# Attention over prompt and paged cache: the four turns of a kind in one plan, with the page streams of neighbouring pairs side by side

## The chip, the cores and the metric

The kernel runs on one core of a Trainium2 chip. The metric is the device time of one execution in microseconds, here the median of three runs.

## The reference

The reference is one step of a decoder layer. Each row of `x_prompt` (1024 tokens) and `x_sample` (8 sequences of 8 new tokens, 2048 cached keys each) is normalized and projected to q, k and v of two head groups. What the change touches is the attention of both groups, for prompt and samples:

```python
def diff_attention(q, k, v, q_pos, k_pos, rel_bias, lam, subln_g, lam_init):
    ...
    s = jnp.einsum('bqhcd,bkhcd->bchqk', qf, kf) * (HEAD_DIM ** -0.5)
    ...
    p = jax.nn.softmax(s, axis=-1)
    w = p[:, 0] - lam * p[:, 1]
    o = jnp.einsum('bhqk,bkhe->bqhe', w, v.astype(jnp.float32))
    ...

def stick_breaking_attention(q, k, v, q_pos, k_pos):
    ...
    a = jnp.where(mask, jnp.exp(log_beta + suffix), 0.0)
    o = jnp.einsum('bhqk,bkhd->bqhd', a, v.astype(jnp.float32))
```

The cached keys and values of a sample lie in pages of 128 rows, 16 a sequence, found by `page_table`; the 8 new rows are a 17th page here. After the attention come the output projection, the routed experts and the last norm, none of which the change edits.

## The kernel before, in words

`step_kernel` runs stages one after another: `project`, `attention(DIFF)`, `attention(STICK)`, `sample_heads_out`, `mix_out`, `route`, `experts`, `combine`. A kind (DIFF or STICK) has four turns (`TURNS`). In turn `it` it computes one 128-wide head block of the prompt, in eight tiles of 128 rows (`PT`), and beside it the samples of one pair of sequences (`PAIR`), all heads of the kind.

Steps of the prompt tile i: `score` (q k products into a ring of three PSUM places, L818), `soft` (softmax or stick weights, VectorE and ScalarE), `out` i n (transposes of the weights, L839; with the last n the product with v, L852 or L856) and, in DIFF, `turn_out` (L863). Steps of the samples: `page` p (eight transposes of the keys of page p, two sequences by four blocks, L874, copied to `kT_page` by ScalarE for even and VectorE for odd p), `page_scores` g (L895, into `s_ps`), `weigh` (the sample weights, which need all keys of the row), `turn` g (their transposes, L908), `apply` p (the product with value page p, L923), then `rows` and `heads`.

`attention_plan` (L532) merges the prompt's steps with the sample's by planned times (`SPANS`), for one turn, and each engine runs the plan's steps that it has, in that order, in a loop of four turns. `ring_places` deals the ring's places.

SyncE does not follow the plan. In each turn (L777) it loads `near` (DIFF), q and k of the head when the last turn's scores are done, v when its last product is done (L785), and then all pages: 17 key pages, then 17 value pages into the same buffer `page_rows`. `load_page` (L757) reads two page numbers, waits (keys: `applied` of this page in the turn before, L768; values: `kT_done` of this page) and issues two DMAs of 256 KB. On the other side `page` waits until `page_loaded[p]` shows the keys, and `apply` until it shows the values:

```python
                    if half == 0:
                        sp.wait_ge(applied.sem, applied.after(it, p - D_PAGES))
                    else:
                        sp.wait_ge(kT_done.sem, kT_done.after(it, p))
                    for e in range(PAIR):
                        sp.dma_start(page_rows[0:n, p, e, :, :], src[e]).then_inc(page_loaded[p], 16)
```

## Time and profile before

| | |
|---|---|
| median of three runs | 1896.65 us (1894.92 to 1903.37) |
| the profiled execution | 1898.14 us |
| its span | 1896.3 us |
| TensorE busy | 1422.1 us, 75% |
| VectorE, ScalarE, GpSimd busy | 814.2, 729.8, 296.3 us |
| granted TensorE clock, mean | 0.856 |
| DMA | 370.28 MB, 195 GB/s over the span |

A share of the whole span averages over stages with different limits. The attention stages lie between 390 and 1110 us, and the rows further down are read there: windows (busy time of each engine in a stretch), the timeline of an engine or queue, and the lines of the code with what they waited for. "L874" is a line of the listing above.

### The profile page before, as it was taken

How to read it: one execution, taken by the hardware profiler on the slowest of the kernel's cores; microseconds unless marked ns; L12 is line 12 of the kernel's file. 1: busy time of each engine (PE TensorE's matmuls, PEld its weight loads, DVE VectorE, ACT ScalarE, POOL GpSimd, SP SyncE). 2: the span in 40 equal slices, each digit the busy share in tenths (PEclk: the TensorE clock that was granted, in tenths of full speed). 3: DMA queues.
4: the chain of work that ended last, by engine and by line, in shares of the span. 5: the costliest groups of instructions: out<-in, count | busy, mean ns of one | idle time of the engine just before them, and what ended most of it. 6: DMA issues, size and time to landing. Idle time of an engine off the chain costs nothing. (4 is left out here: it accounts for less than half of the span.)

```text
span 1896.3 us, 30154 instructions
## 1 busy us (share of the span) xinstructions
PE 1422.1 (75%) x8924; PEld 1065.5 (56%) x8924; DVE 814.2 (43%) x1117; ACT 729.8 (38%) x1109; POOL 296.3 (16%) x232
## 2 busy tenths in 40 slices
PE   7999999868878785878787838884468668677650
PEld 4777777745545453545555527674356556566530
DVE  7021122044445453556575752223445454454436
ACT  5122212144545453536354531111255455465521
POOL 1000000000000000000000000000054454554634
PEclk9999999978888887989899979886588888798875
DMA  4333232166666664666667653321587978878847
GB/s 172 91 122 111 78 100 83 50 218 208 212 210 220 219 212 153 216 219 212 218 213 220 216 183 129 132 100 55 198 284 255 320 270 289 306 259 308 279 175 299
DMA packets 233054, 370.28 MB, mean 195 GB/s; under 512 B 21223, under 2 KB 126218, under 8 KB 232970
## 3 DMA queue, kind: packets, MB, share of 16 engines
q1 hardware_dynamic: 218970, 322.23, 51.9%
q0 software_dynamic: 7200, 26.22, 3.7%
q10 hardware_dynamic: 6800, 20.98, 2.8%
q14 instruction: 63, 0.52, 0.1%
q8 instruction: 21, 0.34, 0.1%
HBM read 313.33 MB, written 56.56 MB: 195 GB/s over the span
## 5 line engine op out<-in xcount | busy, mean ns | idle before, releaser
L1866 POOL TENSOR_TENSOR w_down_split<-w_down,w_down_split 128x2048 fp32r<-128x2048 f32 x32 | 167.4, 5231 | 218.1 <-ACT w_down_split L2019 218.1
L874 PE MATMUL turns_and_scores_ps<-ident,pages 128*128 128x128 f32 (+1 forms) x1088 | 162.1, 299 | 50.4 <-DMA pages<-in_cache_s 29.8
L1901 PE MATMUL gate_up_ps<-w_gate_up_split,slot_rows_T 128*128 128x512 f32 x768 | 185.9, 398 | 13.3 <-DVE slot_rows_T L1959 12.2
L874 PEld LDWEIGHTS turns_and_scores_ps<-ident,pages 128*128 128x128 f32 (+1 forms) x1088 | 134.4, 157 | 94.4 <-issue 93.9
L1952 DVE TENSOR_TENSOR w_gate_up_split<-w_gate_up,w_gate_up_split 128x2048 fp32r<-128x2048 f32 x64 | 143.8, 2288 | 92.3 <-ACT w_gate_up_split L2013 92.3
L255 PE MATMUL proj_ps<-w_in_hi,h_T_hi 128*128 128x512 f32 x432 | 174.7, 404 | 9.4 <-DVE w_in_lo L305 9.4
L255 PE MATMUL proj_ps<-w_in_lo,h_T_hi 128*128 128x512 f32 x432 | 171.7, 397 | 0.0
L255 PE MATMUL proj_ps<-w_in_hi,h_T_lo 128*128 128x512 f32 x432 | 171.4, 397 | 0.0
L1901 PEld LDWEIGHTS gate_up_ps<-w_gate_up_split,slot_rows_T 128*128 128x128 f32 x768 | 143.6, 190 | 46.5 <-DVE slot_rows_T L1959 10.3
L2013 ACT ACTIVATE w_gate_up_split<-w_gate_up 128x2048 fp32r<-128x2048 f32 x64 | 119.4, 1915 | 72.6 <-DMA w_gate_up<-in_w_up 42.8
L350 ACT ACTIVATE proj_rows<-proj_ps,sum_squares 128x512 f32<-128x512 f32 x54 | 37.0, 688 | 279.3 <-PE proj_ps L255 261.4
L1451 PE MATMUL mix_out_ps<-w_out_split,oT_split 128*128 128x512 f32 x432 | 117.8, 438 | 32.9 <-DVE oT_split L1487 32.9
L1890 PE MATMUL slot_rows_T_ps<-ident,slot_rows 128*128 128x128 f32 x256 | 48.0, 350 | 125.4 <-DMA slot_rows<-scratch_h,slot_index 125.4
L1451 PEld LDWEIGHTS mix_out_ps<-w_out_split,oT_split 128*128 128x128 f32 x432 | 91.7, 214 | 56.9 <-DVE oT_split L1487 22.2
L825 PE MATMUL turns_and_scores_ps<-head_kT,head_qT 64*128 64x512 f32 (+3 forms) x384 | 94.2, 581 | 31.4 <-DMA head_kT<-scratch_kT 30.2
L1919 PE MATMUL expert_out_ps<-w_down_split,expert_act_T 128*128 128x512 f32 x384 | 116.6, 461 | 0.9 <-DVE expert_act_T L1964 0.9
L1890 PEld LDWEIGHTS slot_rows_T_ps<-ident,slot_rows 128*128 128x128 f32 x256 | 40.1, 182 | 133.8 <-issue 121.2
L801 POOL TENSOR_SCALAR stats<-stats 128x1 f32<-128x1 f32 x32 | 6.1, 191 | 677.8 <-ACT o_squares L1182 677.8
L1191 ACT ACTIVATE k_pages_T<-turns_and_scores_ps 128x1024 f32<-128x1024 f32 (+1 forms) x72 | 67.4, 937 | 115.5 <-PE turns_and_scores_ps L874 115.2
L1040 DVE COPY k_pages_T<-turns_and_scores_ps 128x1024 f32<-128x1024 f32 x64 | 78.3, 1223 | 70.4 <-PE turns_and_scores_ps L874 70.4
L313 DVE COPY qk_transposed<-qkT_ps 128x512 f32<-128x512 f32 x36 | 24.9, 691 | 189.0 <-PE qkT_ps L243 189.0
L255 PEld LDWEIGHTS proj_ps<-w_in_hi,h_T_hi 128*128 128x128 f32 x432 | 83.1, 192 | 28.7 <-DVE w_in_lo L305 11.9
(209 smaller groups left out, 2317.5 us busy)
## 6 DMA issues: line engine op xcount, KB each, us to landing
pages<-in_cache_d SPq DMA_DIRECT2D x256, 256.0 KB, 3.1
pages<-in_cache_s SPq DMA_DIRECT2D x256, 256.0 KB, 3.1
w_gate_up<-in_w_gate SPq DMA_DIRECT2D x32, 1024.0 KB, 8.3
w_gate_up<-in_w_up SPq DMA_DIRECT2D x32, 1024.0 KB, 11.4
w_down<-in_w_down SPq DMA_DIRECT2D x32, 1024.0 KB, 5.4
scratch_moe_out<-expert_out ACTq DMA_DIRECT2D x32, 512.0 KB, 2.6
w_in_now<-in_w_in SPq DMA_DIRECT2D x48, 256.0 KB, 4.7
x_tiles<-in_x SPq DMA_DIRECT2D x9, 512.0 KB, 8.2
```

What stands on the lines that cost most here:

```text
L255: last = pe.matmul(pj_ps[:, n % 3, :], a[:, tile, k, :], b[:, k, :], start=(k == 0 and m == 0), stop=(k == KC - 1 and m == 2))
L825: last = pe.matmul(ring[places["score", i, g]][:, u, 0:k1 - k0], qT[half(u), i * P:(i + 1) * P], kT[half(u), k0:k1], start=True, stop=True)
L874: last = pe.transpose(kT_ps[:, KIND_BLOCKS * e + b, 0:n], page_rows[0:n, p, e, b, :], t.ident[0:n, 0:n])
L1040: dve.tensor_copy(kT_page[:, g % 2, :, at:at + n], blocks_of("page", p)[:, :, 0:n])\
L1191: act.activation(kT_page[:, g % 2, :, at:at + n], blocks_of("page", p)[:, :, 0:n], ACT.Copy)\
L1451: last = pe.matmul(y_ps[:, u, c, :], oT_split[:, u, a, k, :], t.w_out_split[:, b, k, c * BANK:(c + 1) * BANK], start=(k == 0 and m == 0), ...
L1866: pool.tensor_tensor(dn_split[:, u, 1, :, :], w_dn[:, u, :, :], dn_split[:, u, 0, :, :].bitcast(F32), ALU.subtract).then_inc(dn_lo.sem, 1)
L1890: last = pe.transpose(xT_ps[:, half, k * P:(k + 1) * P], rows[:, u, (4 * half + k) * P:(4 * half + k + 1) * P], t.ident[:, :])
L1901: last = pe.matmul(gu_ps[:, u, :], xT[:, u, a, k, :], gu_split[:, u, b, k, :], start=(k == 0 and m == 0), stop=(k == KC - 1 and m == 2))
L1919: last = pe.matmul(y_ps[:, c, :], aT[:, u, a, k, :], dn_split[:, u, b, k, c * BANK:(c + 1) * BANK], start=(k == 0 and m == 0), stop=(k == ...
L1952: dve.tensor_tensor(gu_split[:, u, 1, at, :], w_gu[:, u, at, :, :].rearrange("p k c n -> p k (c n)"), gu_split[:, u, 0, at, :].bitcast(F32 ...
L2013: act.activation(gu_split[:, u, 0, at, :], w_gu[:, u, at, :, :].rearrange("p k c n -> p k (c n)"), ACT.Copy).then_inc(gu_hi.sem, 1)
```

## The change

One plan holds all four turns of a kind; the loops over turns are gone and each step carries its turn. The prompt's tiles run on across heads: scores and softmax of the next head's first tiles stand beside the last tiles of this one. The sample steps of neighbouring pairs overlap in the plan: the `page` steps of pair it+1 begin 0.08 of a turn (`LAG`) after the planned begin of this pair's `turn` and `apply` steps, and end at 0.33 of their own turn. SyncE follows the plan as well: at `apply` it p it loads the keys of page p for pair it+1, at `page` it p the values of page p; the buffer of a page is still one. The head loads stand at the scores of tile 3 of the turn before, and q, k, v, the head's output (and `near` in DIFF) have two buffers. The sample scores (`page_scores`) get a place of the ring instead of `s_ps`, the sample product has a bank of its own (`sO_ps`), STICK's last sample product is made in two parts (keys 0 to 1023, then the rest), and DIFF's reciprocal of the sums stands in `rows`. The output's store moves from ScalarE's queue to SyncE's.

```diff
-N_SOFT = 3
-N_WEIGH = {DIFF: 3, STICK: 2}
-SPANS = {DIFF: ((0.02, 0.45), (0.45, 0.53), (0.56, 1.0)), STICK: ((0.02, 0.45), (0.45, 0.53), (0.56, 1.0))}
+N_WEIGH = {DIFF: 2, STICK: 3}
+
+FIRST_KEYS, LAG, END_KEYS = 0.30, 0.08, 0.33
+WEIGH_AT, USE_AT, END_USE = 0.34, 0.42, 0.30
...
+    tiles = [(it, i) for it in range(TURNS) for i in range(PT)]
+    after = dict(zip(tiles, tiles[1:]))
+    out = scores(0, 0) + scores(0, 1) + soft(0, 0, 0) + soft(0, 0, 1) + soft(0, 0, 2)
+    for n, (it, i) in enumerate(tiles):
+        one = tiles[n + 1] if n + 1 < len(tiles) else None
+        two = tiles[n + 2] if n + 2 < len(tiles) else None
+        out += soft(*one, 0) if one else []
+        if kind == DIFF:
+            out += soft(*one, 1) if one else []
+            out += scores(*two) if two else []
+            out += turns(it, i)
+            out += [(("turn_out", *tiles[n - 1]), 3)] if n else []
+        else:
+            out += turns(it, i)
+            out += soft(*one, 1) if one else []
+            out += scores(*two) if two else []
+        out += soft(*one, 2) if one else []
+        out += product(it, i)
+        if i == 1 and it:
+            out.append((("store", it - 1), 0))
+    if kind == DIFF:
+        out.append((("turn_out", *tiles[-1]), 3))
+    return out + [(("store", TURNS - 1), 0)]
...
-    for steps, (begin, end) in zip((pages, weigh, use), SPANS[kind]):
-        of, done = sum(w for _, w in steps), 0
-        for step, w in steps:
-            timed.append((begin + (end - begin) * done / of, step))
-            done += w
+    for it in range(TURNS):
+        pages = []
+        for p in range(D_PAGES):
+            pages.append((("page", it, p), 2))
+            if p >= 2 and p % 2 == 0:
+                pages.append((("page_scores", it, p // 2 - 1), 1))
+        pages.append((("page_scores", it, S_GROUPS - 1), 1))
+        use = [(("turn", it, g), 1) for g in range(V_GROUPS)]
+        use += [(("apply", it, p), 2) for p in range(D_PAGES)] + [(("rows", it), 1), (("heads", it), 1)]
+        step = (TURNS - END_USE) / TURNS
+        begin = it * step
+        timed += spread_over(pages, 0 if it == 0 else begin - step + USE_AT + LAG, FIRST_KEYS if it == 0 else begin + END_KEYS)
+        timed += spread_over([(("weigh", it, n), 1) for n in range(N_WEIGH[kind])], begin + WEIGH_AT, begin + USE_AT - 0.02)
+        timed += spread_over(use, begin + USE_AT, begin + step + END_USE)
+    timed.sort(key=lambda x: x[0])
+    total = sum(w for _, w in prompt) / TURNS
...
+        name, _, *args = step
...
+        both = name == "page_scores" and kind == DIFF and args[0] == S_GROUPS - 2 or \
+            name == "score" and kind == DIFF and chunks[args[1]][1] < chunks[args[1]][3] < chunks[args[1]][2]
...
+        sO_ps = ps("sample_o_ps", [P, 2 * P])
 
...
-                            src.append(kv[bass.ds(it * (PAIR * DEC_SEQ) + (SEQ + e * DEC_SEQ), DEC_SEQ), cols])
-                    if half == 0:
-                        sp.wait_ge(applied.sem, applied.after(it, p - D_PAGES))
-                    else:
+                            at = SEQ + (it * PAIR + e) * DEC_SEQ
+                            src.append(kv[at:at + DEC_SEQ, cols])
+                    if half == 1:
                         sp.wait_ge(kT_done.sem, kT_done.after(it, p))
+                    elif it:
+                        sp.wait_ge(applied.sem, applied.after(it - 1, p))
+                    own_wait(sp, t)
                     for e in range(PAIR):
                         sp.dma_start(page_rows[0:n, p, e, :, :], src[e]).then_inc(page_loaded[p], 16)
 
+                def load_head(it):
+                    u, block = it % 2, it + TURNS * kind
+                    if it >= 2:
+                        sp.wait_ge(sc_done.sem, sc_done.after(it - 1, -1))
+                    sp.dma_start(qT[:, u, :], t.qT[:, block, 0:SEQ]).then_inc(qk_loaded[u], 16)
+                    sp.dma_start(kT[:, u, :], t.kT[:, block, 0:SEQ]).then_inc(qk_loaded[u], 16)
...
+                    sp.dma_start(v[:, u, :, :], kv[0:SEQ, it * P + HALF_W:(it + 1) * P + HALF_W]
+                                 .rearrange("(t p) n -> p t n", p=P)).then_inc(v_loaded[u], 16)
+
+                def page(it, p):
+                    load_page(it, p, 1)
+
+                def apply(it, p):
+                    if it + 1 < TURNS:
+                        load_page(it + 1, p, 0)
+
+                def score(it, i, g):
+                    if chunks[g][0:2] == (3, 0) and it + 1 < TURNS:
+                        load_head(it + 1)
+
...
-                        kept(sp, it, "score", PT - 1, n_chunks - 1, turns_back=1)
...
-                    for half in range(2):
-                        for p in range(D_PAGES):
-                            load_page(it, p, half)
+                    sp.dma_start(near[:, 0, :], distances(t, H_DIFF, P, NEAR)).then_inc(near_loaded[0], 16)
+                load_page(0, 0, 0)
+                load_page(0, 1, 0)
+                load_head(0)
+                for p in range(2, D_PAGES):
+                    load_page(0, p, 0)
+                for name, *args in plan:
+                    if name in steps:
+                        steps[name](*args)
+                for u in range(2):
+                    sp.wait_ge(oT_stored[u], 16 * (TURNS // 2))
 
             @block.gpsimd
...
+                        kept(pe, "page", it, p)
+                    place_free(pe, "page_scores", it, g)
+                    s_ps = ring[places["page_scores", it, g]]
...
                         pe.wait_ge(so_kept.sem, so_kept.after(it, -1))
                     pe.wait_ge(page_loaded[p], it * 64 + 64)
...
+                            kept(dve, "page_scores", it, g)
                         dve.wait_ge(sscan.sem, sscan.after(it, 0))
-                        dve.tensor_tensor(sW[:, :], sW[:, :], s_left[:, 1:KEYS + 1], ALU.mult).then_inc(sweighed.sem, 1)
+                        first = PER_TURN * PAGE
+                        keys = slice(0, first) if n == 1 else slice(first, KEYS)
+                        dve.tensor_tensor(sW[:, keys], sW[:, keys], s_left[:, keys.start + 1:keys.stop + 1], ALU.mult)\
+                           .then_inc(sweighed.sem, 1)
 
...
-                with act.Fori(0, TURNS) as it:
...
-                    act.dma_start(t.oT[:, bass.ds(it + TURNS * kind, 1), 0:SEQ].rearrange("p a n -> p (a n)"), oT[:, :])\
-                       .then_inc(oT_stored, 16)
-                act.wait_ge(oT_stored, 16 * (TURNS + 1))
+                for name, *args in plan:
```

What this does to the order, at two places.

**SyncE, page loads.** Before, in the loop of a turn in DIFF: one key page of the 17 that stand in a row, one value page of the 17 that follow.

```order
L760 ISA
L760 TENSOR_LOAD page_ids
L760 ISA x3
L760 TENSOR_LOAD page_ids
L760 ISA x2
L766 REGISTER_ALU
L770 ISA [waits pages_applied_0]
L770 DMA pages<-in_cache_d 128x512
L770 ISA
L770 DMA pages<-in_cache_d 128x512
```

```order
L760 TENSOR_LOAD page_ids
L760 ISA x2
L760 TENSOR_LOAD page_ids
L760 ISA x2
L768 REGISTER_ALU
L770 ISA [waits kT_in_psum_0]
L770 DMA pages<-in_cache_d 128x512
L770 ISA
L770 DMA pages<-in_cache_d 128x512
```

Now, in DIFF, the first page of pair 1 from its wait for the apply of pair 0 on, and right behind it the values of the same page:

```order
L786 ISA [waits pages_applied_0]
L786 DMA pages<-in_cache_d 128x512
L786 ISA
L786 DMA pages<-in_cache_d 128x512
L775 TENSOR_LOAD page_ids
L775 ISA x2
L775 TENSOR_LOAD page_ids
L775 ISA x2
L786 ISA [waits kT_in_psum_0]
L786 DMA pages<-in_cache_d 128x512
L786 ISA
L786 DMA pages<-in_cache_d 128x512
```

The register work ahead of a key page's numbers (one ISA row at L760, one REGISTER_ALU) is gone, and the two kinds of page load alternate, each with a wait of its own, where they stood in two blocks.

**TensorE, DIFF, page transposes.** Before, pages 6 to 8 of a turn; the applies of the pair before are all done by then, in the turn before (`pages` is the page buffer, `turns_and_scores_ps` the ring):

```order
L681 REGISTER_ALU [waits page_loaded6_0]
L874 MATMUL turns_and_scores_ps_0<-ident,pages 128x128 [waits ring_place0_read_0]
L874 MATMUL turns_and_scores_ps_0<-ident,pages 128x128 x7
L681 REGISTER_ALU [waits o_normed_done_0]
L863 MATMUL turns_and_scores_ps_0<-ident,o_normed 128x128 [waits ring_place1_read_0]
L895 MATMUL page_scores_and_o_ps<-k_pages_T,q_by_block 32x256 [waits sample_far_kept_0,ring_place1_read_0,ring_place2_read_0]
L895 MATMUL page_scores_and_o_ps<-k_pages_T,q_by_block 32x256 x7
L852 MATMUL o_ps<-head_v,weights_T 128x128 [waits o_kept_0,ring_place2_read_0]
L874 MATMUL turns_and_scores_ps_0<-ident,pages 128x128 [waits page_loaded7_0,ring_place2_read_0]
L874 MATMUL turns_and_scores_ps_0<-ident,pages 128x128 x7
```

Now, pages 1 to 3 of pair 1 (L919) among the applies of pair 0 (L965), without most of the rows that continue a group (x3, x4, x7):

```order
L965 MATMUL sample_o_ps<-pages,sample_weights_T 32x256 [waits page_loaded1_0]
L965 MATMUL sample_o_ps<-pages,sample_weights_T 32x256 x3
L884 MATMUL turns_and_scores_ps_0<-ident,mixed 128x128 [waits ring_place2_read_0,softmaxes_mixed_0]
L919 MATMUL turns_and_scores_ps_0<-ident,pages 128x128 [waits page_loaded1_0,ring_place0_read_0]
L908 MATMUL turns_and_scores_ps_0<-ident,o_normed 128x128 [waits ring_place1_read_0,o_normed_done_0]
L965 MATMUL sample_o_ps<-pages,sample_weights_T 32x256 [waits page_loaded2_0]
L919 MATMUL turns_and_scores_ps_0<-ident,pages 128x128 [waits page_loaded2_0,ring_place2_read_0]
L897 MATMUL o_ps<-head_v,weights_T 128x128 [waits o_kept_0,ring_place2_read_0]
L935 MATMUL turns_and_scores_ps_0<-k_pages_T,q_by_block 32x256 [waits ring_place0_read_0,q_by_block_done_0]
L965 MATMUL sample_o_ps<-pages,sample_weights_T 32x256 [waits page_loaded3_0]
L919 MATMUL turns_and_scores_ps_0<-ident,pages 128x128 [waits page_loaded3_0,ring_place1_read_0]
```

Behind the apply of page p (`sample_o_ps<-pages`) there are now no steps or one or two of the prompt, and then the transposes of page p of the next pair. This pattern holds for pages 0 to 12 at each of the three changes of pair, in both kinds; pages 13 and 14, and 15 and 16, stand in twos (apply, apply, transposes, transposes).

## Rows read from the trace of the kernel before

**Rows 1.** Windows of DIFF, STICK and one DIFF turn; columns in its first line

```profile
core 0: us, PE busy (x) PEld busy (x) DVE busy (x) ACT busy (x) POOL busy (x), PEclk, DMA share, GB/s
...
390.10:745.70 355.60, 289.78 (x2420) 192.23 (x2420) 175.62 (x300) 173.57 (x372) 23.65 (x64) 0.85 0.66 209
758.70:1109.70 351.00, 284.14 (x2820) 187.93 (x2820) 216.83 (x224) 171.39 (x264) 0.00 (x0) 0.91 0.67 212
567.70:656.30 88.60, 72.39 (x605) 47.64 (x606) 43.71 (x76) 43.39 (x93) 5.92 (x16) 0.85 0.67 216
```

**Rows 2.** Timeline of SyncE's queue: start us, us, then what and how often

```profile
...
564.12 0.38 SPq L786 DMA_DIRECT2D head_v<-out_new_kvd  x1
566.69 37.78 SPq L770 DMA_DIRECT2D pages<-in_cache_d  x32
604.75 0.83 SPq L770 DMA_DIRECT2D pages<-out_new_kvd  x2
607.23 35.24 SPq L770 DMA_DIRECT2D pages<-in_cache_d  x32
...
```

**Rows 3.** The lines that load pages (L770, L760): ns min/median/max

```profile
L770 SPq DMA_DIRECT2D pages<-in_cache_d x256: 332/333/634, 387.3 to 731.2; - x128
...
  PE turns_and_scores_ps L874: 41.2, 23
...
DMA to landing us min/median/max: 2.5/3.1/5.4
...
L760 SPq TENSOR_LOAD <-page_ids x512: 261/270/1694, 385.2 to 1097.7; - x171
```

**Rows 4.** Timeline of TensorE at the edge between DIFF's turns 1 and 2

```profile
...
566.93 0.47 PE L863 MATMUL turns_and_scores_ps<-ident,o_normed 128*128 128x128 f32 x1 [0.74 <-DVE o_normed L1019]
571.17 1.94 PE L874 MATMUL turns_and_scores_ps<-ident,pages 128*128 128x128 f32 x8 [1.74 <-DMA pages<-in_cache_d]
573.92 1.94 PE L874 MATMUL turns_and_scores_ps<-ident,pages 128*128 128x128 f32 x8 [0.81 <-DMA pages<-in_cache_d]
...
```

**Rows 5.** Timeline of TensorE inside DIFF's turn 1, from tile 4 on

```profile
...
517.16 1.13 PE L825 MATMUL turns_and_scores_ps<-head_kT,head_qT 64*128 64x512 f32 x4
521.46 1.09 PE L874 MATMUL turns_and_scores_ps<-ident,pages 128*128 128x128 f32 x8
...
524.49 0.66 PE L874 MATMUL turns_and_scores_ps<-ident,pages 8*128 8x8 f32 x8
...
538.49 0.47 PE L863 MATMUL turns_and_scores_ps<-ident,o_normed 128*128 128x128 f32 x1 [6.47 <-DVE o_normed L1019]
...
543.60 1.07 PE L923 MATMUL page_scores_and_o_ps<-pages,sample_weights_T 128*32 128x256 f32 x16
...
545.66 0.64 PE L923 MATMUL page_scores_and_o_ps<-pages,sample_weights_T 128*32 128x256 f32 x8
...
561.89 2.05 PE L852 MATMUL o_ps<-head_v,weights_T 128*128 128x128 f32 x16 [0.28 <-ACT weights_T L1172]
...
```

**Rows 6.** Windows of 10 us at the edges of turns

```profile
567.00:577.00 10.00, 7.07 (x29) 4.92 (x29) 3.88 (x11) 2.30 (x8) 0.00 (x0) 0.50 0.78 252
845.00:855.00 10.00, 4.17 (x19) 3.03 (x20) 1.13 (x5) 2.96 (x4) 0.00 (x0) 0.57 0.79 253
```

**Rows 7.** Timeline of TensorE in STICK's turn 0

```profile
...
785.18 1.13 PE L825 MATMUL turns_and_scores_ps<-head_kT,head_qT 64*128 64x512 f32 x4
...
801.54 0.66 PE L874 MATMUL turns_and_scores_ps<-ident,pages 8*128 8x8 f32 x8
...
819.42 0.64 PE L923 MATMUL page_scores_and_o_ps<-pages,sample_weights_T 128*32 128x256 f32 x8
...
```

**Rows 8.** Timeline of SyncE's queue at the start of DIFF and of STICK

```profile
...
382.85 0.37 SPq L780 DMA_DIRECT2D near_bias<-scratch_near  x1
...
384.62 0.38 SPq L786 DMA_DIRECT2D head_v<-out_new_kvd  x1
...
752.83 0.37 SPq L775 DMA_DIRECT2D near_bias<-scratch_bias  x1
...
```

More of the change, by code:

```diff
@@ new lines, in spread_over, with prompt_steps, scores, soft @@
+def spread_over(steps, begin, end):
+    of, done, out = sum(w for _, w in steps), 0, []
+    for step, w in steps:
+        out.append((begin + (end - begin) * done / of, step))
+        done += w
+    return out
+def prompt_steps(kind):
+    chunks = score_chunks(kind)
+    def scores(it, i):
+        return [(("score", it, i, g), SCORE_COST[kind]) for g, c in enumerate(chunks) if c[0] == i]
+    def soft(it, i, n):
+        return [(("soft", it, i, n), 2 + 2 * i)]
+    def turns(it, i):
+        return [(("out", it, i, n), 10) for n in range(len(turned_groups(kind, i)))]
+    def product(it, i):
+        return [(("out", it, i, len(turned_groups(kind, i))), 3 + 2 * i)]
+    tiles = [(it, i) for it in range(TURNS) for i in range(PT)]
[21 more added lines that the diff above has]
+    return out + [(("store", TURNS - 1), 0)]
@@ L602, in ring_places @@
     for step in plan:
-        name, *args = step
-        if name not in ("score", "page", "turn", "turn_out") and not (
+        name, _, *args = step
+        if name not in ("score", "page", "page_scores", "turn", "turn_out") and not (
                 name == "out" and args[1] < len(turned_groups(kind, args[0]))):
@@ L611, in ring_places @@
         total[place] += 2 if both else 1
-    return places, reads, total
+    return places, reads
 def attention(nc, t, kind):
@@ L772, in _ @@
+                steps = dict(score=score, page=page, apply=apply, store=store)
                 if kind == DIFF:
```

312 lines of the change are left out of this document (127 added, 185 removed).

## Prediction

> **What bounds the kernel now.** I read the windows of the two attention stages first. DIFF takes 355.6 us and STICK 351.0 us of a span of 1896.3 us [rows 1]; nothing outside them is edited. In one turn of 88.6 us TensorE is busy 72.4 us, VectorE 43.7 and ScalarE 43.4, the DMA share is 0.67 and the granted clock 0.85 of 2.4 GHz. So no compute engine is full: 16.2 us of each turn are gaps of TensorE, and part of its work runs at 1.2 GHz.
>
> The timeline of SyncE's queue comes next, because SyncE issues every page load. In the turn shown it issues from 566.69 us to 643.5 us almost without a break: 32 DMAs of key pages in 37.78 us, two of new keys, then 32 DMAs of value pages in 35.24 us [rows 2]. A page is two DMAs (two sequences), so a page of keys costs SyncE (37.78 - 0.85) / 15 = 2.46 us and a page of values (35.24 - 0.85) / 15 = 2.29 us. The reason is in the queue's instructions: each DMA takes 0.33 us to issue and each of a cache page needs a page number that is first read from SBUF, 0.27 us [rows 3]. SyncE is thus busy for about 80 of 88.6 us. The point to see is that before the change SyncE never stands still on a page: all 17 key loads go out together when the last turn has ended, and when value page p is issued, key page p was turned long ago.
>
> The timeline of TensorE shows what a turn's edge costs: waits of 0.74, 1.74 and 0.81 us around the first steps, and eight page transposes that take 1.94 us there and 1.09 us later in the turn [rows 4, 5]. The windows show the clock: 0.50 in the 10 us at the edge [rows 6], against 0.85 over the turn [rows 1].
>
> **What the change does to time.** It has two halves of opposite sign.
>
> *Taken away.* The stops at a turn's edge: 3.3 us of waits and at most 3.5 us of half clock (7.07 us busy at 0.50 [rows 6]), and SyncE's register work on keys (2.46 to 2.29 us a page). The 6.5 us in which TensorE waits for the sample softmax [rows 5] may go as well or stay, since the sample softmax still needs all keys of its row. Three edges of each kind: 6 x 6.8 = 41 us, 6 x 13.3 = 80 us with that wait.
>
> *Added.* The buffer of a page stays single, and its loads are now issued in the plan's order. Key page p of the next pair may be loaded only when value page p of this pair is applied (pages_applied), and the plan puts the transposes of that very page directly behind: the order on TensorE is apply p, one prompt step or none, page p of the next turn. The order on SyncE alternates too: keys of p (waits for pages_applied), values of p (waits for kT_in_psum), keys of p+1. Both engines take their steps in order. So for p = 0 to 12 at each of three edges of each kind, 13 x 6 = 78 pages, a page goes through a closed chain:
> - TensorE's end to SyncE's issue 0.2 us (a product at 561.89 + 2.05 releases the DMA issued at 564.12 [rows 2, 5]);
> - second DMA of the page 0.5 us after the first (0.83 us for the two DMAs of new keys, less the second's own 0.33 [rows 2, 3]);
> - issue to landing 3.1 us, median of all page loads [rows 3];
> - eight transposes, 1.09 us at full clock or 1.94 at half [rows 4, 5]; I take 1.3;
> - TensorE's end to SyncE again 0.2 us;
> - SyncE issues the values of p and reads the numbers for p+1: one page of its pitch, 2.3 us. Meanwhile TensorE does apply p+1 (0.64 us [rows 5]) and the prompt steps between.
>
> Sum 7.6 us a page, in which TensorE stands idle for about 3.5 us. Pages 13 and 14, and 15 and 16, stand in twos in the plan, so one landing serves both: about 9 us a pair, 18 us. The head loads of the next turn (four DMAs, 382.85 to 385.00 us before [rows 8], with register work that goes; I take 1.8 us) fall into the same stretch. One edge: 13 x 7.6 + 18 + 1.8 = 119 us.
>
> From the last page's transposes to the first apply of the same pair the sample weights are made. Before, that takes 543.60 - 524.49 = 19.1 us in DIFF and 819.42 - 801.54 = 17.9 in STICK [rows 5, 7]. I take 17 for each, as little prompt work stands between them now.
>
> The first turn: SyncE issues 17 key pages, 17 value pages and two sets of head loads before it reaches the first keys of pair 1: 32 x 2.3 + 2.4 + 3.6 = 79 us. DIFF starts issuing at 383 us and STICK at 753 us [rows 8]. The last turn's end, from scores of tile 4 on: before, 567.4 - 517.2 = 50 us in DIFF, of which page transposes, sample scores and the sample softmax wait, some 13 us, are not there any more: 37 us. In STICK, whose first turn ends at about 845, 845 - 785 = 60, less some 19: 41 us [rows 4, 5, 7].
>
> Sum: DIFF 79 + 3 x 119 + 3 x 17 + 37 = 524 us, from 383 to 907 us, where it ended at 745.7: +161. STICK 79 + 357 + 51 + 41 = 528 us, where it took 1109.7 - 753 = 357: +171. Together +332 on the profiled execution's 1898.1 us: 2230 us. The median of the runs shown is 1.5 us lower, which I take off: 2229, say **2230 us**.
>
> Free of charge I take these: sample scores in the ring of PSUM places (their 9 readings a turn are ScalarE's and VectorE's old ones; both engines stand idle half the turn, and in the chain still more), the divided sample product of STICK, the reciprocal moved behind the applies, two sets of head buffers, the output's store on SyncE (0.35 us, four a kind). Without that cover the split product and nine more uses of the ring would cost at most 1 us a turn, 8 us.
>
> **Where the trace of before is no guide.** It shows no chain in which a page waits for another page. The landing in it is 2.5 us at least and 5.4 at most, with 209 GB/s in flight [rows 1, 3]; in the chain only one page (0.5 MB in 3.6 us) is. Less traffic can only help, but a page's two DMAs still fall together, so I keep the median, 3.1, and take 2.5 as the lower end: 6.8 us a page with transposes at full clock. The clock is the other unknown. The turn as a whole, 82% busy, has 0.85 [rows 1]; ten microseconds at an edge have 0.57 with 4.2 us busy [rows 6]. In the chain it is busy about half of the time. At 1.2 GHz throughout, transposes take 1.94, and the prompt steps between page p and apply p+1 double and outrun SyncE's 2.3 us by some 0.7 on average: 9.0 us a page.
>
> The Trainium skill ("DMA: Bandwidth & Descriptors", Anatomy of one DMA) gives a fixed 2.0 us plus the bytes at 436 GB/s, measured on GpSimd's path, which would be an estimate of 2.6 us for 256 KB, and says under "Latency and other measured facts" that a lighter load on HBM shortens the fixed part. By the trace's 3.1 us the total is 2230; by that rule it would be 78 x 0.5 = 39 us less, 2191.
>
> The same skill ("TensorE: Matmul & The Clock Gate", HAM oscillation) warns that a wait for DMA in every step sends the array back to half clock each time. By that rule the sum would be the 9.0 us period's; the rows at the edges agree in kind.
>
> **Rivals.**
> - *The chain is shorter or only partly closed* (landing 2.5 or less, weights ready early): with 6.0 us a page and 12 us of weights, 78 x 1.6 + 6 x 5 = 155 less: 2075 us. For it: the minimum of the landings. Against: the median at a similar load.
> - *SyncE's pitch alone rules* (landing hidden): 2 x 2.3 = 4.6 us a page, 17 pages 78 us. DIFF 79 + 3 x 80 + 51 + 37 = 407, STICK 411: +98, 1995 us. For it: SyncE is full today. Against: the plan leaves at most one prompt step, 0 to 1.1 us, to hide 3.6 us.
> - *Faster*: the loads come in time and the edges close, 41 to 80 us less: about 1835 us. It decides if TensorE has 3.8 us or more of work between apply p and page p of the next pair, and SyncE isn't behind. The plan's two streams overlap as meant, and DMA and TensorE both have room (0.67, 72 of 88.6 us [rows 1]). Against it stands the order of both queues.
> - *Half clock and worse*: more than 9.0 us a page as softmax steps queue behind page copies on VectorE and ScalarE, beyond 2340 us.
> - *Nothing measurable*: gain and loss cancel.
>
> **Numbers.** Forecast 0.80 (2120 to 2340), shorter chain 0.06, SyncE's pitch 0.04, faster 0.05, no difference 0.02, over 2340 us 0.03. Range: 6.8 us a page and 12 us of weights give 2230 - 62 - 30 = 2138, and I round down to 2120 for what a tail may lose; 9.0 us a page gives 2230 + 109 = 2339. About 0.5% is what a measurement of this kernel can tell from no change. Faster 0.05, same 0.02, slower 0.93.
>
> **What would show it.** Right: SyncE's page issues in the middle of a kind come as pairs 3 to 4 us apart with the queue standing still between, some 7.6 us from keys p to keys p+1; the idle time before the page transposes, put down to the DMA of pages, is 2.5 to 3.5 us a page, some 250 us in sum where it is 41 now [rows 3]; DMA throughput falls to about 150 GB/s in the attention slices; the clock there is between 0.6 and 0.9. Wrong: transposes that follow an apply within 2 us, page issues in unbroken rows, or a stage of under 400 us.

## The result, and the profile after

The changed kernel takes **2320.2 us** (median of four runs, 2315.6 to 2321.6) against 1898.0 us of the kernel before (four runs, 1894.9 to 1903.4): ratio 1.222, 95% interval 1.218 to 1.225, 422 us slower. The profiled execution took 2315.6 us, its span is 2313.8 us, 417.5 us more than before.

The windows of TensorE and the others, same columns as [rows 1]: DIFF's first turn as far as SyncE's first key load for pair 1, the overlap of pairs 0 and 1, twelve page periods inside it, the overlap of pairs 1 and 2, and DIFF's end.

```profile
382.00:463.30 81.30, 45.56 (x374) 31.87 (x374) 31.99 (x66) 30.69 (x66) 2.97 (x8) 0.77 0.78 252
463.30:582.60 119.30, 67.34 (x474) 42.34 (x476) 26.15 (x42) 28.05 (x60) 3.71 (x10) 0.72 0.41 133
467.10:567.10 100.00, 54.40 (x374) 35.62 (x374) 22.05 (x34) 21.67 (x42) 2.97 (x8) 0.72 0.39 127
613.00:733.70 120.70, 72.27 (x479) 45.91 (x479) 26.63 (x40) 29.54 (x60) 3.71 (x10) 0.73 0.41 131
890.00:953.00 63.00, 48.44 (x374) 29.26 (x373) 34.51 (x66) 31.42 (x74) 6.48 (x17) 0.86 0.05 19
```

In the overlaps every engine has room: TensorE is busy 56 to 60% of the time, the DMA share is 0.41 where a turn before had 0.67 [rows 1]. That is the picture of a chain of waits, not of a full resource. In the last 63 us there is no next pair, and almost nothing is loaded (19 GB/s).

The timeline of SyncE's queue, which answers to [rows 2]:

```profile
463.28 119.25 SPq L786 DMA_DIRECT2D pages<-in_cache_d  x62
...
588.10 0.94 SPq L786 DMA_DIRECT2D pages<-in_cache_d  x2
...
1339.25 117.15 SPq L786 DMA_DIRECT2D pages<-in_cache_s  x62
```

62 page DMAs are 31 page loads, 16 of keys and 15 of values, two DMAs each. They take 119.25 us, 3.85 us a load, where 16 loads took 35 to 38 us before, 2.2 to 2.4 us each [rows 2]. Between single pages the queue stands still. Narrow windows of the same timeline show one period, keys of page 3, values of page 3, keys of page 4:

```profile
489.90 0.86 SPq L786 DMA_DIRECT2D pages<-in_cache_d  x2
...
494.74 0.87 SPq L786 DMA_DIRECT2D pages<-in_cache_d  x2
...
497.00 0.89 SPq L786 DMA_DIRECT2D pages<-in_cache_d  x2
```

TensorE beside it, pages 1 to 4 of pair 1 (to compare with [rows 4]):

```profile
475.47 1.94 PE L919 MATMUL turns_and_scores_ps<-ident,pages 128*128 128x128 f32 x8 [3.41 <-DMA pages<-in_cache_d]
...
484.20 1.94 PE L919 MATMUL turns_and_scores_ps<-ident,pages 128*128 128x128 f32 x8 [3.79 <-DMA pages<-in_cache_d]
485.93 2.26 PE L897 MATMUL o_ps<-head_v,weights_T 128*128 128x128 f32 x10
488.12 1.07 PE L935 MATMUL turns_and_scores_ps<-k_pages_T,q_by_block 128*32 128x256 f32 x16
489.01 0.61 PE L965 MATMUL sample_o_ps<-pages,sample_weights_T 128*32 128x256 f32 x8
493.42 1.07 PE L919 MATMUL turns_and_scores_ps<-ident,pages 128*128 128x128 f32 x8 [3.80 <-DMA pages<-in_cache_d]
494.42 0.76 PE L965 MATMUL sample_o_ps<-pages,sample_weights_T 128*32 128x256 f32 x8
500.87 1.94 PE L919 MATMUL turns_and_scores_ps<-ident,pages 128*128 128x128 f32 x8 [5.69 <-DMA pages<-in_cache_d]
```

Read the two together. The apply of page 3 (L965) ends at 489.6, its keys for pair 1 are issued at 489.90, and TensorE, with nothing to do in between, stands still for 3.80 us until they are there. When it has turned them (493.42 + 1.07) SyncE issues the values (494.74), reads the next page numbers, and issues the next keys 2.26 us later. The sum over the kernel is in the costliest groups of instructions; below it the landing time of all page loads:

```profile
L919 PE MATMUL turns_and_scores_ps<-ident,pages 128*128 128x128 f32 (+1 forms) x1088 | 199.0, 343 | 379.5 <-DMA pages<-in_cache_s 190.1 <-DMA pages<-in_cache_d 184.6 <-DMA pages<-out_new_kvd 3.6
...
DMA to landing us min/median/max: 2.4/2.9/7.4
```

The idle time of TensorE that page loads end is 378.3 us (190.1 + 184.6 + 3.6) where it was 41.2 [rows 3]: 337 of the 417 us. The transposes themselves grew from 162.1 to 199.0 us busy, as more of them run at half clock (1.94 us for eight and not 1.09). The landing did not grow: median 2.9 us, before 3.1 [rows 3]. Of the 62 loads of the first overlap alone it is 2.8 us (2.5 to 3.6).

**Where the 417 us lie.** DIFF goes from its first load at 382.3 to its last turn_out at 951.7, 569 us; STICK from 961.5 to TensorE's last head step at 1522.4, 561 us. By the prediction's parts (start of a pair's key loads, end of its last page transposes, start of the next pair's key loads):

| | predicted | DIFF | STICK |
|---|---|---|---|
| first turn | 79 | 81.0 | 79.1 |
| three edges | 357 | 130.6, 130.1, 125.4 = 386 | 127.7, 127.6, 126.0 = 381 |
| two gaps for the weights | 34 | 19.2, 23.0 = 42 | 20.2, 23.1 = 43 |
| last weights and last turn's end | 54, 58 | 60.2 | 57.1 |
| sum | 524, 528 | 569 | 561 |

### The profile page after: what moved, and what is told of

Same layout as the page of the kernel before. It is cut to its first block and busy times, and to the rows that moved or that the text cites. A ratio compares the mean times of both kernels' runs of the same rounds, so it can differ in the third digit from the quotient of the medians.

```text
span 2313.8 us, 28556 instructions
## 1 busy us (share of the span) xinstructions
PE 1535.2 (66%) x8924; PEld 1127.6 (49%) x8924; DVE 812.2 (35%) x1121; ACT 728.2 (31%) x1106; POOL 298.2 (13%) x232
## 5 line engine op out<-in xcount | busy, mean ns | idle before, releaser
L919 PE MATMUL turns_and_scores_ps<-ident,pages 128*128 128x128 f32 (+1 forms) x1088 | 199.0, 343 | 379.5 <-DMA pages<-in_cache_s 190.1
L919 PEld LDWEIGHTS turns_and_scores_ps<-ident,pages 128*128 128x128 f32 (+1 forms) x1088 | 160.7, 181 | 437.0 <-issue 436.8
L1080 DVE COPY k_pages_T<-turns_and_scores_ps 128x1024 f32<-128x1024 f32 x64 | 78.4, 1225 | 341.6 <-PE turns_and_scores_ps L919 341.6
L1937 PE MATMUL gate_up_ps<-w_gate_up_split,slot_rows_T 128*128 128x512 f32 x768 | 186.1, 398 | 13.1 <-DVE slot_rows_T L1995 12.6
L1937 PEld LDWEIGHTS gate_up_ps<-w_gate_up_split,slot_rows_T 128*128 128x128 f32 x768 | 143.8, 191 | 46.4 <-DVE slot_rows_T L1995 10.3
L870 PE MATMUL turns_and_scores_ps<-head_kT,head_qT 64*128 64x512 f32 (+3 forms) x384 | 110.6, 671 | 11.6 <-DMA head_kT<-scratch_kT 10.9
L965 PE MATMUL sample_o_ps<-pages,sample_weights_T 128*32 128x256 f32 (+1 forms) x1088 | 106.5, 474 | 0.0
```

What stands on the lines that cost most here:

```text
L870: last = pe.matmul(ring[places["score", it, i, g]][:, u, 0:k1 - k0], qT[half(u), it % 2, i * P:(i + 1) * P], kT[half(u), it % 2, k0:k1], s ...
L919: last = pe.transpose(kT_ps[:, KIND_BLOCKS * e + b, 0:n], page_rows[0:n, p, e, b, :], t.ident[0:n, 0:n])
L965: last = pe.matmul(sO_ps[rows, :], sT[0:n, p, rows], page_rows[0:n, p, c // 2, b:b + 2, :], start=(p == 0), stop=(p == NEW))
L1080: dve.tensor_copy(kT_page[:, g % 2, :, at:at + n], blocks_of("page", it, p)[:, :, 0:n])\
L1937: last = pe.matmul(gu_ps[:, u, :], xT[:, u, a, k, :], gu_split[:, u, b, k, :], start=(k == 0 and m == 0), stop=(k == KC - 1 and m == 2))
```

## The experiments

Twelve kernels were run. The first three were run once each (a difference of some 10 us is not told apart there), all others four times. Beside each ran the kernel before, 1895.2 to 1897.9 us in its medians.

### A little more distance between the streams: e1_lag20 and e6_lag12

```diff
-FIRST_KEYS, LAG, END_KEYS = 0.30, 0.08, 0.33
+FIRST_KEYS, LAG, END_KEYS = 0.30, 0.20, 0.33
```

> The changed kernel with LAG 0.20 instead of 0.08 and nothing else: in the plan the page transposes of the next pair trail the applies by some three pages; buffer, queues, ring and steps stay. Theory (a closed chain per page: apply, key load, transposes, value load, in two queues that take their steps in order): the landing is hidden behind three pages of other work, SyncE's pitch of 2 x 2.3 us a page rules, 78 x (8.3 - 4.6) = 289 us less than 2320: about 2035 us (1980 to 2100), and TensorE's idle time before page transposes falls from 379 us to under 100. Rival 1 (the single buffer or SyncE's waits cost the time whatever the lag): 2250 to 2320 us. Rival 2 (half clock and ring places in short supply, not the landings): above 2200 us.

Measured: **2001.9 us**, 318 less than the changed kernel, in the range. One sign missed: TensorE's idle time that page loads end fell to 153 us and not under 100. The second run put only one page step more between apply p and page p of the next pair:

```diff
-FIRST_KEYS, LAG, END_KEYS = 0.30, 0.08, 0.33
+FIRST_KEYS, LAG, END_KEYS = 0.30, 0.12, 0.33
```

> LAG 0.12 in place of 0.08: in the plan one more page step (two in place of none or one) now stands on TensorE between apply p and the transposes of page p of the next pair. My theory (a chain closed over one page): with one page of slack the loop from one page to the next but one holds two pages, so a page costs SyncE's pitch of 4.6 us or little more, 4.6 to 6 us in place of 8.3, 78 pages, about 260 us less: 2060 us (1990 to 2150). Rival (the loss goes down evenly with LAG, from 2320 at 0.08 to 2002 at 0.20): 2214 us.

Measured: **2018.3 us** (2011.5 to 2020.2), ratio 1.064 (1.059 to 1.069). It is in the range, and the loss does not go down evenly with LAG: one page of slack gives back 302 us, the next two or three only 16 more (against a single run). SyncE's queue in both, first of LAG 0.20, then of 0.12:

```profile
462.83 71.45 SPq L786 DMA_DIRECT2D pages<-in_cache_d  x62
...
564.98 70.67 SPq L786 DMA_DIRECT2D pages<-in_cache_d  x62
```

```profile
464.50 71.20 SPq L786 DMA_DIRECT2D pages<-in_cache_d  x62
...
567.03 71.09 SPq L786 DMA_DIRECT2D pages<-in_cache_d  x62
```

The same 62 DMAs now take 71 us, 2.3 us a page of keys or of values: SyncE's own pitch [rows 2]. This is what "closed chain over one page" means. As soon as the loop from a page back to itself holds two pages, its length of some 8 us is divided by two (an estimate of 4 us a page), and SyncE's 4.6 us for keys and values are longer than that. TensorE still waits for loads, 178 us in e6, but now at SyncE's pitch and no longer for a landing in every page.

Why are they still 106 and 123 us slower than before? In e1 a turn lasts 102.2 us (462.8 to 565.0), and SyncE's page loads fill only the first 71.5 us. In the other 30.7 us the weights of the pair are made, and SyncE issues one more page of the cache, the new rows and the next head's loads. Windows of e1_lag20, the whole turn and its second part:

```profile
462.80:565.00 102.20, 70.89 (x552) 45.60 (x553) 36.15 (x65) 37.95 (x80) 4.80 (x12) 0.79 0.59 188
534.30:565.00 30.70, 18.99 (x120) 12.34 (x121) 13.86 (x29) 11.33 (x25) 1.83 (x4) 0.72 0.34 110
```

### Three more places for pages: e2_slots3

```diff
-        page_rows = sb("pages", [P, D_PAGES, PAIR, KIND_BLOCKS, P])
+        page_rows = sb("pages", [P, SLOTS, PAIR, KIND_BLOCKS, P])
...
-                    elif it:
-                        sp.wait_ge(applied.sem, applied.after(it - 1, p))
+                    elif it * D_PAGES + p >= SLOTS:
+                        sp.wait_ge(applied.sem, applied.after(*divmod(it * D_PAGES + p - SLOTS, D_PAGES)))
```

`SLOTS` is `D_PAGES + 3`; pages take the places in rotation, each apply step issues the key load for the place that it has freed, the values have semaphores of their own, and the plan is the changed kernel's.

> The changed kernel's plan with LAG 0.08 untouched, but the page buffer has 20 places in rotation instead of 17: key page p of the next pair needs only that page p-3 of this pair is applied, and is issued at that step (values have semaphores of their own). Theory: as with the longer lag, the landing is hidden and SyncE's pitch of 4.6 us a page rules: about 2035 us (1980 to 2100). Rival (TensorE's order with page transposes between applies is itself slow, by ring places and copies): above 2200 us.

Measured: **1956.1 us**, 24 below the lower end, 364 us less than the changed kernel. How far it fell was a miss, and why it is 46 us below e1 no run separated. The order of TensorE is untouched here and the loss falls all the same, so it is not the new order that costs, but that a load waits for an apply that stands directly ahead of its transposes.

### The clock and SyncE's order: e3_warm, e5_swap, e12_warm_swap

e3 has TensorE do 16 transposes of the identity, into the ring place that the page's transposes then overwrite, ahead of each wait for a key page (the wait for that place now stands ahead of them):

```diff
+                    if it:
+                        for _ in range(16):
+                            pe.transpose(kT_ps[:, 0, :], t.ident[:, :], t.ident[:, :])
                     pe.wait_ge(page_loaded[p], it * 64 + 32)
```

> The changed kernel with 16 idle transposes of the identity on TensorE ahead of each wait for a key page from pair 1 on, written into the ring place that the page's own transposes overwrite: 1.1 us per eight at full clock, 2.2 us in all, where TensorE waits for 3.4 us or more anyway. They only keep it busy. Theory: the chain has two parts, SyncE's (3.5 us to the landing, 1.07 us of transposes, 0.25, 2.3 us of the value load = 7.1 us) and TensorE's, which is longer where the steps between run at 1.2 GHz. With the clock near 1 the period falls from 8.3 to about 7.3 us: 78 less, 2240 us (2210 to 2280). Rival (the clock costs nothing since the landing hides it): 2320 us or more.

Measured: **2293.2 us**, 27 less: a miss, 13 us above the upper end. The clock did rise, from 0.72 to 0.88 over twelve pages, and the time of these pages hardly fell. Window of pages 0 to 12 of pair 1, of e3_warm (the changed kernel's twelve periods: 100.00 us, above):

```profile
467.40:563.80 96.40, 69.51 (x566) 51.01 (x566) 22.05 (x34) 21.68 (x42) 2.97 (x8) 0.88 0.38 132
```

e5 leaves the clock alone. SyncE holds back the values of page p until it has issued the keys of page p+1:

```diff
                 def page(it, p):
-                    load_page(it, p, 1)
+                    held.append((it, p))
+                    flush(1)
```

(`flush(1)` issues all but the last held page; the steps `apply`, after its key load, and `weigh` issue what is left.)

> Same plan, but SyncE issues the key load of page p+1 ahead of the value load of page p, so that its 2.3 us for the values lie beside the landing of the keys. My theory (the closed chain runs mostly through TensorE: apply, landing of 3.1 us, transposes at half clock, prompt step, next apply; SyncE's part is the later one only in the shorter periods of 7.1 to 7.5 us): 0.3 to 1 us of the 8.3 us a page goes, 78 pages, 25 to 80 us less, 2240 to 2300 us, most likely 2280. Rival (SyncE's alternating steps are the main part of the chain): 2.3 us a page go, about 180 us less, 2140 us or less. Rival (order of issue means nothing): 2320 us.

Measured: **2242.1 us** (2238.0 to 2243.9), ratio 1.183 (1.177 to 1.188), 78 less: in the range, at its lower end. Both together:

> Both single edits together: 16 idle transposes ahead of each key-page wait (alone 27 us less) and the key load of the next page issued ahead of the value load (alone 78 us less). My theory (the chain from one page to the next has two branches of nearly equal length, through SyncE's value issue, 7.1 us, and through TensorE's steps at half clock, 8.3 us on average, and each edit shortens one): together a page costs the landing and TensorE's steps at full clock, about 6.3 us in place of 8.3, 78 pages: 155 us less, 2165 us (2130 to 2200). Rival (the two gains simply add): 2215 us. Rival (the idle transposes come in the way once the waits are shorter): 2242 us or more.

Measured: **2187.6 us** (2184.6 to 2192.0), ratio 1.154 (1.151 to 1.157), 133 less than the changed kernel, where the single gains add up to 105. The twelve periods of pages 0 to 12 in the windows of e5_swap and of e12_warm_swap:

```profile
468.50:554.70 86.20, 52.34 (x375) 33.63 (x376) 22.04 (x34) 21.67 (x42) 2.38 (x7) 0.75 0.43 142
```

```profile
467.70:550.40 82.70, 67.66 (x566) 51.85 (x567) 22.05 (x34) 21.57 (x42) 2.65 (x8) 0.90 0.46 151
```

Divided by twelve, a page takes 8.33 us in the changed kernel, 8.03 with the clock up, 7.18 with SyncE's order changed, 6.89 with both. In this edge the two gains just add (0.30 and 1.15, together 1.44); over the kernel they give 28 us more than their sum, about 0.35 us a page, beside a single run of e3. e12 is in its range, 23 us above my likely value and 27 below the rival's sum. That each branch hides part of the other's gain is thus likely, not shown beyond doubt. What is shown is what each edit gives: SyncE's order 78 us alone and 106 with the idle transposes, the idle transposes 27 us alone and 55 with SyncE's order. The 27 and 55 us are lower bounds for what the clock is worth, since the idle transposes take 1.9 to 2.0 us of TensorE themselves and in e12 sometimes fill the wait to its end, so that they may hold up a page. The idle time ended by page loads fell with them, 378 us, 245.5 in e3, 325.3 in e5, 171.8 in e12.

### The streams apart, all else of the change kept: e4_apart

```diff
-FIRST_KEYS, LAG, END_KEYS = 0.30, 0.08, 0.33
-WEIGH_AT, USE_AT, END_USE = 0.34, 0.42, 0.30
+FIRST_KEYS, LAG, END_KEYS = 0.45, 0.46, 0.45
+WEIGH_AT, USE_AT, END_USE = 0.45, 0.56, 0.0
```

These are the spans of the kernel before, in the plan over four turns: keys 0.02 to 0.45 of a turn, applies from 0.56 on. The tiles that run on across heads, the double head buffers, the loads in the plan's order stay.

> The changed kernel with the spans of the kernel before: pages of a turn at 0.02 to 0.45, weights, applies at 0.56 to 1.0, so that no page of the next pair stands before the last apply of this one; tiles run on across heads, head buffers are double, keys of the next pair are loaded at the applies and values at the page steps. Theory: no chain, since a key page is loaded half a turn ahead, and the stops at a turn's edge go: 41 to 80 us below the kernel before, about 1840 us (1815 to 1875). Rival 1 (writing the turns out or the new waits on SyncE cost time in themselves): 1900 us or more. Rival 2 (loads at the pace of the plan are too late in the dense stretches, 17 pages at 2.3 us = 39 us in 0.45 of a turn): no change, 1880 to 1910 us.

Measured: **1841.9 us** (1838.9 to 1844.7), ratio 0.971 (0.969 to 0.973): 54 us faster than the kernel before and 478 faster than the changed one. Two lines of numbers hold the whole loss. A turn of it:

```profile
463.10:543.60 80.50, 67.28 (x616) 46.02 (x615) 43.85 (x77) 43.80 (x96) 5.94 (x16) 0.92 0.74 239
```

It takes 80.5 us where one took 88.6 [rows 1], and the scores' wait for the head's k is 8.9 us in sum over the kernel, 30.2 before (L870 and L825 in the groups of instructions). The two waits for the first page loads at the edge, 1.74 and 0.81 us [rows 4], have gone too: in the two turns from 463 to 623 us no idle time of the page transposes is put down to a load.

### How far apart: e7_lag32 and e8_begin50

```diff
-FIRST_KEYS, LAG, END_KEYS = 0.45, 0.46, 0.45
+FIRST_KEYS, LAG, END_KEYS = 0.45, 0.32, 0.45
```

> The separated spans that gave 1842 us, but with LAG 0.32 in place of 0.46: the next pair's pages begin 0.12 of a turn before the last applies of this one. 12 or more page or apply steps stand between apply p and page p. My theory (nothing is lost as soon as SyncE is not held by a page that was just applied; SyncE's 78 us a turn then rules): no more than 15 us from 1842, 1825 to 1860 us. Rival (any overlap of two pairs' pages costs, in proportion to its length): some 15 to 60 us more, 1860 to 1900 us.

```diff
-FIRST_KEYS, LAG, END_KEYS = 0.45, 0.46, 0.45
-WEIGH_AT, USE_AT, END_USE = 0.45, 0.56, 0.0
+FIRST_KEYS, LAG, END_KEYS = 0.40, 0.40, 0.42
+WEIGH_AT, USE_AT, END_USE = 0.42, 0.50, 0.05
```

> All spans moved earlier (keys to 0.42 of a turn, weights at 0.42, applies from 0.50 to 1.04, the next pair's pages from 0.90), so that pages spread over 0.51 of a turn in place of 0.46 and the two kinds of load overlap for 0.14 of a turn. My theory: again SyncE's pitch rules, 1842 us within 20. It would be lower, about 1825, if the unevenness of SyncE's work over a turn still costs; higher, above 1862, if the weights now come late because less prompt work covers the sample softmax.

Measured: **1851.5 us** (0.977, 0.973 to 0.981) and **1849.3 us** (0.975, 0.971 to 0.979). The times are where my theory had them. Every run of the two (1851.0 to 1852.7, 1845.0 to 1856.1) is above e4's slowest, so they are slightly worse, by 7 to 10 us (the kernel before ran beside them at 1895.2 us, beside e4 at 1895.9). In e7, with 12 or more page or apply steps between apply p and page p, the overlap costs little, but it brings nothing either. The theory's reason, that SyncE's 78 us rule a turn, falls with the next run.

### What bounds the fastest version: e9_pool_values, e10_turn_out, e11_both

I took SyncE for the bound of e4 (78 of 80.5 us a turn). e9 gives the value pages to GpSimd's queue:

```diff
-                def page(it, p):
-                    load_page(it, p, 1)
...
+                for s in plan:
+                    if s[0] == "page":
+                        lend[0](s[1], s[2], 1, pool)
+                    elif kind == DIFF and s[0] == "out" and last_out[s[1:3]] == s:
+                        rstd(s[1], s[2])
```

> The separated spans of the 1842 us run, with the value pages issued by GpSimd (which is busy 6 of 80 us a turn) in place of SyncE; SyncE keeps the key pages, about 39 of its 78 us a turn. My theory (with the spans apart, SyncE's pitch sets the turn: 80.5 us with TensorE busy 67.3): a turn falls to about 72 us, eight turns, 60 us less: 1780 us (1755 to 1815). Rival (the turn is set by TensorE's waits for softmax results and the DMA share of 0.74, SyncE only happens to be full): 1842 within 10. Rival (GpSimd's issue of a page costs more than SyncE's 2.3 us and its wait for the page transposes holds up the norm's work): above 1852 us.

Measured: **1839.4 us** (0.971, 0.968 to 0.973). The theory fell; the rival of 1842 us within 10 came true. SyncE now has its 35 to 38 us of keys and then stands still, and a turn takes 78.4 us (from 454.5 to 532.9 and on to 611.3) where e4 has 80.5 and 79.8; over the kernel 2.5 us are left of that. SyncE's full queue was not the limit. e9's groups over two turns (463 to 623 us) name TensorE's largest wait, and it is the same one in e4 and before:

```profile
L913 PE MATMUL turns_and_scores_ps<-ident,o_normed 128*128 128x128 f32 x16 | 5.6, 347 | 18.0 <-DVE o_normed L1064 18.0
```

e10 moves that step behind the product of the next tile, in e4's kernel; e11 does the same in e9's:

```diff
-            out += [(("turn_out", *tiles[n - 1]), 3)] if n else []
...
         out += product(it, i)
+        out += [(("turn_out", *tiles[n - 1]), 3)] if n and kind == DIFF else []
```

> The separated spans of the 1842 us run, and in DIFF the transpose of a tile's normed output (turn_out of tile i-1) stands one prompt step later in the plan, behind the product of tile i. In that run TensorE waits there 17.0 us in 160 us (two turns, 16 tiles) for VectorE's o_normed. My theory (with the spans apart a turn is set by TensorE's waits, not by SyncE): the product of some 1 us now covers most of each wait; 32 tiles at about 1.06 us, of which a half to all go: 17 to 34 us less, 1808 to 1826 us, most likely 1817. Rival (SyncE's pitch of 78 us a turn is the next limit at once, so little shows): 1832 to 1845 us.

> The same shift of turn_out together with the value pages issued by GpSimd. If TensorE's waits set the turn, the same as the shift alone within 8 us; if SyncE is the next limit behind them, 10 us or more below the shift alone: about 1805 us.

Measured: **1843.7 us** (0.972, 0.969 to 0.974) and **1844.6 us** (0.975, 0.971 to 0.979): nothing gained. e10 is a miss; e11 came out as its first branch says, within 8 us of e10, so SyncE was not the next limit behind this wait. Over the kernel the wait fell from 36.0 to 19.1 us and came back at two other places. TensorE's groups in e10 over the whole kernel:

```profile
L897 PE MATMUL o_ps<-head_v,weights_T 128*128 128x128 f32 x288 | 45.6, 312 | 7.8 <-ACT weights_T L1217 7.8
L950 PE MATMUL turns_and_scores_ps<-ident,sample_weights 128*128 128x128 f32 (+1 forms) x136 | 30.7, 394 | 42.1 <-DVE sample_weights L1118 21.7 <-ACT scores L1182 20.2
...
L908 PE MATMUL turns_and_scores_ps<-ident,o_normed 128*128 128x128 f32 x32 | 10.5, 328 | 19.1 <-DVE o_normed L1059 19.1
```

The 20.2 us behind ScalarE's `scores` and the 7.8 behind `weights_T` are not in e4 (its L950 waited 21.4 us, of which 21.2 for the sample weights). The premise of the expectation, 32 tiles at 1.06 us each, was an average over unlike waits. The timelines show it, first e4, then e10, at the same place in the turn:

```profile
526.14 0.48 PE L908 MATMUL turns_and_scores_ps<-ident,o_normed 128*128 128x128 f32 x1 [6.55 <-DVE o_normed L1059]
```

```profile
524.54 1.94 PE L950 MATMUL turns_and_scores_ps<-ident,sample_weights 128*128 128x128 f32 x8 [5.04 <-ACT scores L1182]
```

Of e4's 36.0 us, 25.5 are four such waits, one in each turn (6.54, 6.55, 5.87 and 6.54 us). They stand ahead of the transposes of the sample weights, where the kernel before waited 6.47 us [rows 5]. In e10 the same stop is there, four times 5.04 us = 20.2 us, one step further on. So e10 did not take away the largest wait, it moved it.

What sets a turn of 80 us stays open. SyncE as the only limit is excluded by e9, and e11 excludes that SyncE was hidden behind the moved step. The stop once a turn at the sample softmax, 5 to 6.5 us in DIFF and some 5 in STICK (4.0 to 4.6 and 0.8 to 0.9 ahead of L950), is in e4, e9 and e10 alike; no run took it away, so it is an untested candidate, beside the short waits for softmax results of VectorE and ScalarE. e4 and e9 are the fastest versions found, equal within their spread, and e4 is the simpler one.

## Why the prediction was right, and by how much it was short

- **The total** was 90 us short, 2320 for 2230, and inside the range of 2120 to 2340 only near its upper end.
- **The chain** was there as described: apply p, issue, landing, transposes, values and page numbers, next keys. e1, e2, e4 and e6 each open it in another way and take 302 to 478 us away. The rivals that hide the landing (SyncE's pitch alone, 1995 us) describe e6 and e1, 2018 and 2002 us: two page steps between were enough for them, and the plan had none or one.
- **The period** was mis-sized. The step was "Sum 7.6 us a page"; it measured 8.33 in the first edge and 8.42 on average over the 72 periods from page 0 to 12 at all six edges. SyncE's side of it is as predicted: keys issued to transposes 3.5 us, transposes 1.07 at full clock, to the values' issue 0.25, to the next keys 2.26, together 7.1, and the shortest periods are 7.1 to 7.5 us. (7.6 is more than 7.1 because the sum holds the 0.2 us behind the apply as well as SyncE's 2.3, though they lie on two branches of which only the later counts, and because of the 1.3 for 1.07.) I had put the apply and the prompt steps fully beside SyncE's 2.3 us and given the half clock 0.2 us (1.3 for 1.09). Both were too little. In 49 of the 72 periods the eight transposes took 1.94 us. And between pages 2 and 3 the ten products (2.26 us), the page scores (1.07) and the apply (0.61) outlast SyncE, and that period is 9.2 us (484.20 to 493.42). In the first edge four of the twelve periods are of this kind and take 8.7 to 10.3 us; the other eight take 7.8 on average. An edge came to 125 to 131 us and not 119: 53 of the 78 us that the two stages miss.
- **The weights' gap** was 17 us in the sum and 19.2 to 23.1 in the trace, 17 us over four gaps. Some 0.9 us of each is the first apply and its issue, which the 17 did not hold. 17 was taken below the 17.9 and 19.1 of [rows 5, 7] because little prompt work would stand between; it did not get shorter, and in DIFF the granted clock in the gaps was 0.64 and 0.61, where the same stretch before had 0.73. What lengthened the gaps no run separated.
- **The ends** were right for the first turn (81.0 and 79.1 against 79) and for STICK's tail (57.1 against 58), and 6 us short for DIFF's tail. 7 us of the difference lie outside the two stages.
- **The landing**: the trace has 2.9 us over all page loads and 2.8 in the first overlap, between the 3.1 taken and the 2.6 us that is an estimate from the Trainium skill's fit ("DMA: Bandwidth & Descriptors", Anatomy of one DMA). In the overlap the page's figure is 0.2 us off and the row of before 0.3. The total by the skill's figure, 2191, would have been 129 us too low, since the other terms were short.
- **The clock**: of 2.4 GHz 0.72 was granted in the chain, inside the 0.6 to 0.9 foreseen. The skill's rule ("TensorE: Matmul & The Clock Gate", HAM oscillation) that waits for DMA in every step bring half clock agrees with the trace in kind, not each time: eight transposes behind waits of 3.41 and 3.79 us took 1.94 us, behind one of 3.80 us 1.07. The range's 9.0 us for half clock throughout was not reached: in 23 of the 72 periods the eight transposes were faster than 1.94 us, down to 1.06. What the clock is worth is small beside the loss: e3 raised it to 0.88 and won 27 us, and with SyncE's order changed the same edit won 55.
- **The signs** came in kind: the queue stands still between single pages, 127 to 133 GB/s where I said 150, the idle time before page transposes 378 us where I said some 250. "TensorE stands idle for about 3.5 us a page" was right: of the 95 waits that a page load ends, 91 are 3.4 us each on average (309 us). I had counted 78 of them, without the pairs, and left out the four long ones, so 378 us came for some 250. The long ones are the first page of each kind (13.7 and 13.1 us) and the first page of pair 1 in each (21.7 and 20.4).
- **The faster rival** (1835 us) named the right gain: once the streams are apart, the rest of the change as a whole is worth 54 us, inside the 41 to 80 us; its parts were not run singly. Its first condition, TensorE work of 3.8 us between apply p and page p, is nearly met with LAG 0.12 (4.1 us at page 2, 3.6 at page 3), and that kernel is slower than before all the same. The second, that SyncE isn't behind, is not: SyncE issues its loads in 71 of 102 us without a break and TensorE waits for them. That the loads must be spread over the whole turn is argued from these windows and from e7's time; no run changed it alone.
- **The rival beyond 2340 us** was missed by 20 us in time, but not by its cause: TensorE's scores of pages waited 0.4 us in all for page copies (L935 behind `k_pages_T`).

## What to carry to other kernels

With a single buffer per page, the distance in the consumer's order between "last use of the old page" and "first use of the new one" is the only prefetch that there is; count it in steps before two streams are laid side by side, and check that it is at least a landing plus the issuing queue's work for the other stream. One page more of distance, or three more places, was worth over 300 us here. When a wait is cut and the time stays, list where the waits went, one by one and not as a mean: e4's 36 us at one line were for the most part one long stop a turn, and in e10 it stood one step further on.

## What the runs showed of the hardware that was not expected

- Keeping TensorE busy with idle transposes during the DMA waits did raise the granted clock (0.72 to 0.88), but on this chain it brought 0.3 us of 8.3 a page (12 periods, e3).
- A queue that issues nearly without a break need not be the bound: SyncE at 78 of 80.5 us a turn could lose half its work (e9) without any change in time.
- GpSimd's queue issued a page of two DMAs in 1.14 us, 2.4 us from page to page with the page numbers, about SyncE's 2.3. The median from issue to landing of DIFF's pages was 6.0 us there and 4.0 on SyncE's queue in the same kernel (e9), where SyncE alone had 3.1 over all pages (e4), and neither showed in the time.
